# Weighted sums of the modulation vectors on GpSimd instead of VectorE, beside two feed-forward stages

### What is the reference?

```python
# block 1, twice
x = layer_norm(ALPHA * x + 0.5 * ((silu(x @ w_gate) * (x @ w_up)) @ w_down), ln_g, ln_b)
...
# block 3
cond = jax.nn.silu(c)                                  # (1, 1024)
mod = (cond @ ada_w[l] + ada_b[l])[:, None, :]         # (1, 6144)
sh1, sc1, gt1, sh2, sc2, gt2 = jnp.split(mod, 6, axis=-1)
h = rmsnorm_3(x, norm1_g[l]) * (1.0 + sc1) + sh1
```

### Which lines change?

The chunk's two weighted rows are added to the accumulator by GpSimd, as a scaling into a temporary tile and an addition, where VectorE used one fused instruction. The work is put in GpSimd's program behind the four scalings of X, for both stages. The ring slot's release and TensorE's wait now name GpSimd's flag.

```diff
 def ada_chunk(b, a, i, q):
     if i < 12:
-        b.chunk(("ada", i, q), "ada_w_3", down_rows(2, 2 * q), [(i * 512, 512)], lambda: a.g.dve.at("acc", i, q))
+        b.chunk(("ada", i, q), "ada_w_3", down_rows(2, 2 * q), [(i * 512, 512)], lambda: a.acc.at("acc", i, q))
 ...
-def vector_ada_step(b, a, i, q, accs):
+def gpsimd_ada_step(b, a, i, q, accs, tmp):
-    dv = b.nc.vector
+    gp = b.nc.gpsimd
     if i >= 12:
         return
     acc, w = accs[i % 2], b.w(("ada", i, q))
-    dv.wait_ge(*b.loaded(("ada", i, q)))
+    gp.wait_ge(*b.loaded(("ada", i, q)))
     if q == 0:
-        dv.wait_ge(*a.g.act.at("cond"))
+        gp.wait_ge(*a.g.act.at("cond"))
         if i > 1:
-            dv.wait_ge(*a.g.pe.at("columns", i - 2))
-        dv.tensor_scalar(acc, w[:, 0, :], b.cond[:, 0:1], None, MUL).then_inc(*a.g.dve.up())
+            gp.wait_ge(*a.g.pe.at("columns", i - 2))
+        gp.tensor_scalar(acc, w[:, 0, :], b.cond[:, 0:1], None, MUL).then_inc(*a.acc.up())
     for k in range(0 if q else 1, 2):
-        dv.wait_ge(*a.g.dve.now())
-        x = dv.scalar_tensor_tensor(acc, w[:, k, :], b.cond[:, 2 * q + k:2 * q + k + 1], acc, MUL, ADD)
-        x.then_inc(*(a.g.dve.up("acc", i, q) if k else a.g.dve.up()))
+        gp.tensor_scalar(tmp, w[:, k, :], b.cond[:, 2 * q + k:2 * q + k + 1], None, MUL).then_inc(*a.acc.up())
+        gp.wait_ge(*a.acc.now())
+        x = gp.tensor_tensor(acc, acc, tmp, ADD)
+        x.then_inc(*(a.acc.up("acc", i, q) if k else a.acc.up()))
+        gp.wait_ge(*a.acc.now())
 ...
 def tensor_ada_columns(b, a, i, accs):
-    pe.wait_ge(*a.g.dve.at("acc", i, 3))
+    pe.wait_ge(*a.acc.at("acc", i, 3))
 ...
 class Ffn:
+        self.product = a.take(f"{tag}_product", 512) if plain == 11 else self.hid[:, 21, :]
 ...
 def vector_ffn(b, s):
-        vector_ada_step(b, s.ada, s.ada_from + m // 4, m % 4, s.acc)
 ...
 def gpsimd_ffn(b, s, ready):
         gp.tensor_scalar(b.X[:, t, :], b.X[:, t, :], ALPHA, None, MUL).then_inc(*g.pool.up("alpha", t))
+    for m in range(len(s.order)):
+        gpsimd_ada_step(b, s.ada, s.ada_from + m // 4, m % 4, s.acc, s.product)
 ...
         self.f1 = Ffn(b, self.ada, "f1", "ffn1", "ln1", 0)
+        self.ada.acc = self.f1.g.pool
```

### What does the profiler show before the change?

One profiled execution on the slowest core, in us unless ns is written; L12 is line 12 of the kernel. 1 busy time (PEld: TensorE's weight loads), 2 busy tenths in 40 slices (PEclk: granted clock), 3 DMA queues, 4 the chain that ended last, 5 costly groups with the idle time before them and its releaser, 6 DMA issues. The chain is left out here.

```text
span 3528.6 us, 45725 instructions
## 1 busy us (share of the span) xinstructions
PE 3464.7 (98%) x17532; PEld 2856.9 (81%) x17532; DVE 2107.9 (60%) x3344; ACT 1497.4 (42%) x2717; POOL 333.9 (9%) x374
## 2 busy tenths in 40 slices
PE   8999999999999999999999999999999999999999
PEld 7887888886777899887887788887787788888887
DVE  5456565678446787763344576667476567672256
ACT  2225344345443355536223363346254243452354
POOL 1000200003000100023000100000000104222100
PEclk9999999999999999999999999999999999999999
DMA  6556421220224334620322243245411320143365
GB/s 235 182 186 202 145 70 54 84 84 25 90 91 154 112 105 144 197 77 18 104 78 90 66 132 96 96 150 167 124 37 31 108 92 27 39 135 100 99 195 161
DMA packets 107974, 386.30 MB, mean 109 GB/s; under 512 B 12060, under 2 KB 14764, under 8 KB 107504
## 3 DMA queue, kind: packets, MB, share of 16 engines
q1 hardware_dynamic: 101088, 364.86, 32.0%
q0 software_dynamic: 4528, 16.43, 1.5%
q10 hardware_dynamic: 2144, 2.10, 0.2%
HBM read 379.13 MB, written 4.21 MB: 109 GB/s over the span
## 5 line engine op out<-in xcount | busy, mean ns | idle before, releaser
L441 DVE TENSOR_TENSOR w_low<-ring,w_high 128x1024 fp32r<-128x1024 f32 (+2 forms) x519 | 651.2, 1256 | 732.4 <-ACT w_high L429 724.5
L465 PE MATMUL bank<-x_low,w_high 128*128 128x512 f32 (+1 forms) x2144 | 839.6, 395 | 16.1 <-DVE w_low L441 9.8
L465 PE MATMUL bank<-x_high,w_low 128*128 128x512 f32 (+1 forms) x2144 | 826.6, 389 | 0.0
L429 ACT ACTIVATE w_high<-ring 128x1024 fp32r<-128x1024 f32 (+2 forms) x519 | 538.7, 1039 | 620.1 <-PE bank L465 257.5
L465 PE MATMUL bank<-x_high,w_high 128*128 128x512 f32 (+1 forms) x2144 | 542.8, 390 | 0.0
L465 PEld LDWEIGHTS bank<-x_low,w_high 128*128 128x128 f32 x2144 | 405.4, 189 | 104.6 <-issue 16.0
L465 PEld LDWEIGHTS bank<-x_high,w_low 128*128 128x128 f32 x2144 | 406.2, 189 | 84.8 <-issue 3.6
L465 PEld LDWEIGHTS bank<-x_high,w_high 128*128 128x128 f32 x2144 | 391.6, 190 | 87.8 <-issue 4.8
L735 PE MATMUL bank<-w_low,x_high 128*128 128x512 f32 (+1 forms) x384 | 147.0, 383 | 1.4 <-ACT z_z L2074 1.3
L737 PE MATMUL bank<-w_high,x_high 128*128 128x512 f32 (+1 forms) x384 | 145.6, 379 | 0.0
L736 PE MATMUL bank<-w_high,x_low 128*128 128x512 f32 (+1 forms) x384 | 145.5, 379 | 0.0
(11 more groups left out here) (746 smaller groups left out, 6963.9 us busy)
## 6 DMA issues: line engine op xcount, KB each, us to landing
ring<-in_W SPq DMA_DIRECT2D x686, 512.0 KB, 3.6
X<-in_x POOLq DMA_DIRECT2D x1, 2048.0 KB, 9.6
x_spill<-X POOLq DMA_DIRECT2D x1, 2048.0 KB, 8.1
X<-x_spill POOLq DMA_DIRECT2D x4, 512.0 KB, 3.6
ring<-in_W SPq DMA_DIRECT2D x4, 432.0 KB, 3.1
out<-X SPq DMA_DIRECT2D x3, 512.0 KB, 5.6
const<-in_consts POOLq DMA_DIRECT2D x1, 1133.0 KB, 11.6
f_hid<-in_xT ACTq DMA_DIRECT2D x4, 256.0 KB, 8.1
```

What stands on the lines that cost most here:

```text
L429: ac.activation(b.UH[u.place][:, 0:u.K * u.n], u.src(), ACT.Copy).then_inc(*b.split.act.up("high", i))
L441: dv.tensor_tensor(b.UL[u.place][:, 0:n], u.src(), b.UH[u.place][:, 0:n].bitcast(F32), SUB).then_inc(*b.split.dve.up("low", i))
L465: i = pe.matmul(out, w[:, k, c], v, start=n == 0 and q == 0, stop=last and q == 3 * K - 1)
```

### How fast was the old version?

| | before |
|---|---|
| median of three runs | 3527.82 us |
| span of the profiled execution | 3528.6 us |
| TensorE busy (matmul) | 3464.7 us, 98% |
| VectorE busy | 2107.9 us, 60% |
| ScalarE busy | 1497.4 us, 42% |
| GpSimd busy | 333.9 us, 9% |
| granted TensorE clock, mean | 0.998 of full speed |
| VectorE's fused multiply-adds of the weighted sums (L963) | 84, median 752 ns |
| the load queue's waits for them, 0 to 460 us | 220.7 us in 44 waits, longest 9.9 us |
| TensorE, VectorE, ScalarE and GpSimd busy in 60 to 160 us | 100.0, 51.7, 22.4 and 0.0 us |

### What happened to the run time?

Slower: a run takes 1.8% more time than it did.

The changed kernel takes 3590.9 us (median of four runs, 3588.82 to 3595.78), beside 3528.45 us for the kernel before on the same chip. The ratio is 1.0179, with a 95% interval of 1.0165 to 1.0194: 62.5 us more. The profiled executions have spans of 3528.6 us before and 3588.2 us after, 59.6 us apart.

The account below looks back on a forecast made before the run. The prediction took TensorE to bound both stages, with late sums holding the load ring. Late starts of 12 + 12 us plus 4 us for drift and restart made 28 us: 3527.8 + 28 = 3556 us, range 3543 to 3579.

Parts of the forecast that it names:

- TensorE bounds the stages, so VectorE's relief is worth nothing: Both stages: TensorE is 98% busy and VectorE has room, so the time VectorE sheds gains nothing.
- In the first stage the first sum starts only behind four scalings of X, the load queue is held, and TensorE waits about 12 us: First stage's start: scalings end at 38.8 us, slot free at 43.3, fifth unit ready at 50.2, needed at 38.1: about 12 us.
- The same at the second stage's start, 12 us: Second stage's start: scalings end at 1177.6 us, first sum 1182.1, unit ready 1189.0, TensorE wants it at 1177.3: 12 us.
- GpSimd needs about 22 us for four units where TensorE takes 22.5, so it just keeps up: Between the starts: eight scalings of about 1.5 us and seven additions of 1.24, with some waits, just keep pace with TensorE.
- 4 us for drift and for a restart of TensorE: Allowance of 4 us for GpSimd's drift over ten groups and for a restart of TensorE.
- If the pair takes 3.5 us, the drift is 26 us: Slower case: GpSimd's pair takes 3.5 us, not 2.8, beside busy VectorE; four units 25 us, drift 26, kernel 3578 us.

### Why the direction and the two starts were right, and the sum less than half

The kernel loses 62.5 us (3528.45 to 3590.9), where 28 were forecast, 3556 us with a range of 3543 to 3579. The main cause is that the queue that loads the weights now waits for GpSimd's weighted sums, and they are late in two ways. Their first one starts behind four scalings of X in both stages, which cost 28.7 us of the 59.6 between the two profiled spans; and in between GpSimd falls behind TensorE, because it and VectorE block each other, which cost most of the other 29.2 us of the first stage. With the sums put first and VectorE's subtraction taking one operand from PSUM, both at once, the kernel took 3532.6 us beside 3529.0, though all sums were still on GpSimd.

- *TensorE bounds the stages, so VectorE's relief is worth nothing.* Right. VectorE's busy time fell by 46 us and nothing became faster; with the two causes below taken away and the sums still on GpSimd, the kernel took 3532.6 us beside 3529.0, not less.
- *In the first stage the first sum starts only behind four scalings of X, the load queue is held, and TensorE waits about 12 us.* Right: 12.08 us. Both ends of the wait came some 1.8 us earlier than forecast, the low half at 48.4 instead of 50.2 us and TensorE's need at 36.4 instead of 38.1: the scalings of X started and ended earlier (25.85 to 36.87 us), and TensorE was ahead by as much. The forecast did not foresee either shift; that they cancel is luck.
- *The same at the second stage's start, 12 us.* Right: 11.93 us. With the sums put ahead of the scalings of X in both stages the kernel took 3562.0 us beside 3531.1, a span 30.1 us shorter than the changed kernel's.
- *GpSimd needs about 22 us for four units where TensorE takes 22.5, so it just keeps up.* This is the step that failed. The eleven groups (a group is the sums beside four units) of the first stage took GpSimd from 36.9 to 318.2 us, 25.6 us each. The lengths used, 1.5 and 1.24 us, were nearly right for GpSimd beside an idle VectorE (1.56 and 1.27 measured). Beside VectorE's subtraction, which reads two operands in SBUF, they became 1.79 and 1.38 on average, with 2.42 for many a scaling that met it. When that subtraction took one operand from PSUM, which leaves the amount of work as it is, the lengths were 1.57 and 1.30, four units took 22.9 us by the spacing of their starts, and the kernel took 3562.0 us beside 3531.1, a span 26.2 us shorter.
- *4 us for drift and for a restart of TensorE.* Mis-sized with it. The drift alone cost 29.2 of the 43.7 us of the first stage: twelve short waits of TensorE for low halves (16.8 us together), one of 2.6 us for a sum, one of 2.3 without a releaser in the profile, and stretches at half the granted clock. Without the collisions the span was 26.2 us shorter, and one wait of 3.6 us for a sum was left, about what the forecast had allowed. The wait of 12 us at either start also brought 2.4 us of half clock in the unit behind it (8.0 instead of 5.6 us).
- *If the pair takes 3.5 us, the drift is 26 us.* This alternative was the real case: a pair took 1.79 + 1.38 us and 0.17 of gaps, 3.3 us. It was named, but held for the less likely case, and its price does not follow from its own lengths: seven pairs of 3.5 us and a scaling of 1.5 are 26 us for four units and not 25, so the drift over ten groups comes to 35 us and not 26, and the time to 3587 us, beyond the range.

The trace of the kernel before already had the warning. VectorE's two fused sums at 35.4 us took 2.18 us while GpSimd was scaling X; two later ones, with GpSimd idle, took 1.53:

```profile
47.55 1.53 DVE L963 SCALAR_TENSOR_TENSOR f_ada<-ring,cond,f_ada 128x512 f32<-128x512 f32 x2
```

The forecast read the first of the two rows for its end and not for its length.

That VectorE was itself slowed did not cost time where it was tried alone. With 80 pairs of a scaling and an addition on GpSimd that nobody waits for, and the sums on VectorE, VectorE's subtraction grew from 1.24 to 1.41 us and its fused sum from 0.77 to 1.00, and the kernel took 3532.8 us beside 3531.1, within the noise. Collisions did no harm either where GpSimd had slack: with 40% of the work of its sums left out the drift was gone, and the 3556.1 us beside 3531.1 are the cost of the late starts alone.

### What carries over to other kernels?

Before work goes to an idle engine, find out what its end releases: here it was a slot of an ordered load queue, so one late sum held back weights that had nothing to do with it. Compare the new owner's pace with the consumer's, using its lengths beside the engine that it will run with and not from stretches where that engine idles; a margin of 2% is none. And when a row of the old trace is longer than its twins, look at which engine was busy beside it.

### What did the runs show of the hardware?

- GpSimd and VectorE exclude each other when VectorE reads two operands in SBUF: the subtraction went from 1.23 to as much as 2.35 us, the scaling from 1.56 to as much as 2.61. VectorE's product with one operand in PSUM overlapped GpSimd's instructions 22 times in the first stage at its usual 0.68 us, and the subtraction with a PSUM operand never left 1.22 to 1.23 us. This agrees with the Trainium skill, "SBUF — State Buffer", "Who interferes with whom".
- A VectorE instruction that reads only one tensor from SBUF is not always free of it. VectorE's scaling of 128x512 fp32 by a value per partition took 0.48 us with GpSimd idle and 1.26 us in each of ten cases beside the 80 pairs.
- On GpSimd the scaling of 128x512 fp32 by a value per partition (1.56 us, one tensor read) is slower than the addition of two such tiles (1.27 us).
- After a wait of 12 us the granted TensorE clock was 0.50 for about 5 us of work. Shorter waits in the drift went with it too: after one of 4.0 us that ended at 224.6 it was 0.51 from 224 to 226 us and 0.64 in the next two, after the waits of 2.4 and 2.3 us that ended near 289 and 310 us it was 0.50 from 290 to 292 and from 310 to 314. The waits of up to 2.1 us between 60 and 140 us left it at 1.00.
